# One recurrence stage of a two-block kernel: outputs by head, one score buffer, the order of a chunk

## The edit

Outputs are formed by head. Each head multiplies Sm by a 128-column stretch of V (twice the 64 that it needs) into its own 128 columns of the PSUM bank, then adds the product of the state, with 64 rows and 64 columns. Sm holds one buffer for each of the two heads of a pair instead of two. The state is 64 columns wide, and its increment goes to the tails of PSUM banks 0 and 1, beside the prefix sums. On TensorE a chunk's work is now in the order of the chunk: scores of pair 0, end sums, the next chunk's sums of pair 0, output of head 0, scores of pair 1, the next chunk's sums of pair 1, outputs of heads 1 to 3, state sum. The merge waits for the output that last read the head's buffer. One cleared region is dropped.

```diff
--- before.py
+++ after.py
@@ -2673,7 +2673,9 @@
 
             def end_sums(i):
 
-                pe.wait_ge(*S["decayed"](2 * i + 2))
+                if i >= 1:
+                    pe.wait_ge(*S["state_new"](i))
+                    pe.wait_ge(*S["decayed"](2 * i + 2))
                 for fb in range(2):
                     mm = pe.matmul(ps[:, fb, TW:BANK], c["gt"], LF[:, i, fb * P:(fb + 1) * P], start=True, stop=True)
                 mm.then_inc(*S["end_sums"].inc())
@@ -2701,50 +2703,48 @@
                         else:
                             score(e, all_, all_, v - 1, qk[r, 2 + fb, ch], qk[r, fb, ch]).then_inc(*S["scored"].inc())
 
-            def outputs(i, fb):
-                if fb == 0:
-                    pe.wait_ge(*S["state_new"](i))
-                pe.wait_ge(*S["masked"](4 * place(i - 1, fb)))
-                pe.matmul(ps[:, 3, fb * P:(fb + 1) * P], Qt[:, i % 2, fb, LEVELS, :], st[:, fb, :], start=True, stop=False,
-                          skip_group_check=True)
-                for h in range(2 * fb, 2 * fb + 2):
-                    for half in range(2):
-                        mm = pe.matmul(ps[:, 3, h * HD:(h + 1) * HD], Sm[:, fb, h % 2, half, :], Vh[:, i, h * HD:(h + 1) * HD],
-                                       start=False, stop=(half == 1), skip_group_check=True)
-                mm.then_inc(*S["o_ready"].inc())
-
-            def state_sum(i):
-                pe.wait_ge(*S["kend_ready"](i + 1))
-                for fb in range(2):
-                    for half in range(2):
-                        r, at = slice(64 * half, 64 * half + 64), fb * P + 64 * half
-                        mm = pe.matmul(ps[r, 3, 2 * P + at:2 * P + at + HD], kend[:, at:at + 64], Vh[:, i, at:at + HD],
-                                       start=True, stop=True, skip_group_check=True)
-                mm.then_inc(*S["state_sum"].inc())
+            def outputs(i, h):
+                fb, r = h // 2, slice(64 * (h % 2), 64 * (h % 2) + 64)
+                j = (i - 1) * HGH + h
+                pe.wait_ge(*S["masked"](4 * ((i - 1) * 2 + fb) + 3 + h % 2))
+                for half in range(2):
+                    pe.matmul(ps[:, 3, h * P:h * P + WIDE], Sm[:, h % 2, half, :], Vh[:, i, h * HD:h * HD + WIDE],
+                              start=(half == 0), stop=False, skip_group_check=True)
+                if j >= 1:
+                    pe.wait_ge(*S["o_ready"](j))
+                pe.matmul(ps[:, 3, h * P:h * P + HD], Qt[r, i % 2, fb, LEVELS, :], st[r, fb, :], start=False, stop=True,
+                          skip_group_check=True).then_inc(*S["o_ready"].inc())
 
             sums(0, 0)
             sums(0, 1)
-            end_sums(0)
-            pe.wait_ge(*S["end_decayed"](1))
-            sums(1, 0)
-            sums(1, 1)
-            scores(1, 0)
-            end_sums(1)
-            pe.wait_ge(*S["state_zero"](3))
-            state_sum(0)
-            for i in range(1, n):
+            for i in range(n):
+                if i >= 1:
+                    scores(i, 0)
+                else:
+                    pe.wait_ge(*S["decayed"](2))
+                end_sums(i)
                 if i + 1 < n:
                     pe.wait_ge(*S["end_decayed"](i + 1))
                     sums(i + 1, 0)
-                scores(i, 1)
+                if i >= 2:
+                    pe.wait_ge(*S["o_used"](i - 1))
+                if i >= 1:
+                    outputs(i, 0)
+                    scores(i, 1)
                 if i + 1 < n:
                     sums(i + 1, 1)
-                outputs(i, 0)
+                if i >= 1:
+                    for h in range(1, HGH):
+                        outputs(i, h)
+                pe.wait_ge(*S["kend_ready"](i + 1))
                 if i + 1 < n:
-                    scores(i + 1, 0)
-                    end_sums(i + 1)
-                outputs(i, 1)
-                state_sum(i)
+                    pe.wait_ge(*S["decayed"](2 * i + 4))
+                for fb in range(2):
+                    for half in range(2):
+                        at = fb * P + 64 * half
+                        mm = pe.matmul(ps[64 * half:64 * half + 64, fb, TW:TW + HD], kend[:, at:at + 64], Vh[:, i, at:at + HD],
+                                       start=True, stop=True)
+                mm.then_inc(*S["state_sum"].inc())
 
         @block.scalar
         def _(act):
@@ -2787,7 +2787,6 @@
 
         @block.vector
         def _(dve):
-            sums_at = ps[:, 3, 2 * P:BANK]
             masks = c["pairs"].bitcast(mybir.dt.int32).rearrange("p (v n) -> p v n", v=LEVELS)
 
             def q_levels(i, fb):
@@ -2796,7 +2795,7 @@
                 dve.wait_ge(*S["decayed"](2 * i + fb + 1))
                 if i >= 1:
                     if i >= 3:
-                        dve.wait_ge(*S["o_ready"](place(i - 3, fb)))
+                        dve.wait_ge(*S["o_ready"](HGH * (i - 2)))
                     dve.tensor_tensor(Qt[:, i % 2, fb, :, :], EX[:, fb, 0:LEVELS + 1, :],
                                       spread(qk[:, fb, ch], [P, LEVELS + 1, P], 1), ALU.mult)
                 dve.tensor_copy(dec[:, i % 2, fb:fb + 1], EX[:, fb, LEVELS, P - 1:P]).then_inc(*S["q_levels"].inc())
@@ -2810,11 +2809,11 @@
                         tile = (e, v % 2)
                         if v == 0:
                             dve.wait_ge(*S["scored"](j + e + 1))
-                            if i >= 2:
-                                dve.wait_ge(*S["o_ready"](place(i - 2, fb)))
+                            if j + e >= 2:
+                                dve.wait_ge(*S["o_ready"](j + e - 1))
                         if tile in last:
                             dve.wait_ge(*S["dve"](last[tile]))
-                        ins = dve.copy_predicated(Sm[:, fb, e, v % 2, :], masks[:, v, :], ps[:, 4 + 2 * e + v // 4, v % 4 * P:(v % 4 + 1) * P])
+                        ins = dve.copy_predicated(Sm[:, e, v % 2, :], masks[:, v, :], ps[:, 4 + 2 * e + v // 4, v % 4 * P:(v % 4 + 1) * P])
                         if v < LEVELS - 2:
                             ins.then_inc(*S["dve"].inc())
                             last[tile] = S["dve"].sent
@@ -2823,8 +2822,7 @@
 
             dve.memset(Sm[:], 0.0).then_inc(*S["state_zero"].inc())
             dve.memset(st[:], 0.0).then_inc(*S["state_zero"].inc())
-            dve.memset(sums_at, 0.0).then_inc(*S["state_zero"].inc())
-            dve.wait_ge(*S["state_zero"](3))
+            dve.wait_ge(*S["state_zero"](2))
             q_levels(0, 0)
             q_levels(0, 1)
             for i in range(n):
@@ -2833,14 +2831,15 @@
                         merge(i, fb)
                     if i + 1 < n:
                         q_levels(i + 1, fb)
+                if i >= 1:
+                    dve.wait_ge(*S["o_ready"](HGH * i))
+                    dve.tensor_copy(OH[:, i - 1, :].rearrange("p (h d) -> p h d", h=HGH),
+                                    ps[:, 3, :].rearrange("p (h d) -> p h d", h=HGH)[:, :, 0:HD]).then_inc(*S["o_used"].inc())
                 dve.wait_ge(*S["q_levels"](place(i, 1)))
                 dve.wait_ge(*S["state_sum"](i + 1))
-                if i >= 1:
-                    dve.wait_ge(*S["o_ready"](place(i - 1, 1)))
-                    dve.tensor_copy(OH[:, i - 1, :], ps[:, 3, 0:2 * P])
                 for fb in range(2):
                     ins = dve.scalar_tensor_tensor(out=st[:, fb, :], in0=st[:, fb, :], scalar=dec[:, i % 2, fb:fb + 1],
-                                                   in1=sums_at[:, fb * P:(fb + 1) * P], op0=ALU.mult, op1=ALU.add)
+                                                   in1=ps[:, fb, TW:TW + HD], op0=ALU.mult, op1=ALU.add)
                 ins.then_inc(*S["state_new"].inc())
                 dve.wait_ge(*S["state_new"](i + 1))
     pr.end()
@@ -3133,7 +3132,7 @@
                     stage_hg(pr, qk, Kt, LF, V, OH, c, {
                         "EX": sv("EX", P, 2, LEVELS + 2, P), "Qt": Qt, "Kl": Kl,
                         "decay": sv("decay", P, 2, 2), "EE": sv("EE", P, 256), "kend": sv("kend", P, 256),
-                        "Sm": sv("Sm", P, 2, 2, 2, P), "state": sv("state", P, 2, P)})
+                        "Sm": sv("Sm", P, 2, 2, P), "state": sv("state", P, 2, HD)})
             with ExitStack() as w:
                 sw = lambda nm, *shape: w.enter_context(nc.sbuf_tensor(f"{nm}_o2", list(shape), F32))
                 stage_out(pr, list(range(XT)), Y, sw("yT", P, 2, KC, P), rows(x2), rows(x3), sw("xt", P, 2, D), sw("res", P, 2, D),
```

## The program it belongs to

```python
def step(S, inp):
    q_c, k_c, v_c, g_c = inp
    gcum = jnp.cumsum(g_c, axis=1)
    seg = gcum[:, :, None] - gcum[:, None, :]
    decay = masked_decay(seg, causal[None, :, :, None, None])
    scores = jnp.einsum('bthk,btshk,bshk->btsh', q_c, decay, k_c)
    o_intra = jnp.einsum('btsh,bshv->bthv', scores, v_c)
    o_inter = jnp.einsum('bthk,bhkv->bthv', q_c * jnp.exp(gcum), S)
    k_end = k_c * jnp.exp(gcum[:, -1:] - gcum)
    S = S * jnp.exp(gcum[:, -1])[..., None] + jnp.einsum('bshk,bshv->bhkv', k_end, v_c)
    return S, o_intra + o_inter
```

## The kernel as it stood

| | before |
|---|---|
| median of three runs | 4100.12 us (4097.14 to 4102.71) |
| the profiled execution | 4102.71 us |
| span of the profile | 4100.9 us |
| TensorE matmul busy over the span | 3832.5 us (93%) |
| VectorE busy over the span | 2018.9 us (49%) |
| recurrence stage, from the span's start | about 3000 to 3126 us |
| TensorE busy, 3055 to 3070 us | 13.03 of 15 us, granted clock 1.00 |
| VectorE busy, 3055 to 3070 us | 11.60 of 15 us |

### Profiler output for the unedited kernel

The page is one execution under the profiler, slowest core; times in us unless marked ns, Lnnn a source line. Parts: engine busy times, 40 slices in busy tenths (PEclk is TensorE's granted clock), DMA queues, the critical chain, the costliest instruction groups (busy, mean ns, idle before and its releaser), DMA issues. The chain is left out here.

```text
span 4100.9 us, 50380 instructions
## 1 busy us (share of the span) xinstructions
PE 3832.5 (93%) x19168; PEld 2359.9 (58%) x19168; DVE 2018.9 (49%) x4126; ACT 1284.0 (31%) x2388; POOL 698.2 (17%) x868
## 2 busy tenths in 40 slices
PE   5999998999999999899999899999878999999998
PEld 3655556755644655477565446666455488448843
DVE  3377455632533477456334312554355444664465
ACT  3244325523512344255244112442632211001100
POOL 2400230011003200500200010113032000430043
PEclk8999999999999999899999999999998999999999
DMA  4101240001021110100011301000000222452244
GB/s 177 44 19 37 102 150 17 2 16 68 15 72 52 49 37 24 57 16 2 21 64 53 92 11 42 21 1 21 21 21 32 97 88 83 164 188 99 83 164 154
DMA packets 108941, 253.69 MB, mean 62 GB/s; under 512 B 5200, under 2 KB 33872, under 8 KB 108320
## 3 DMA queue, kind: packets, MB, share of 16 engines
q1 hardware_dynamic: 103056, 231.86, 16.1%
q10 hardware_dynamic: 4384, 12.58, 0.8%
q0 software_dynamic: 1264, 6.04, 0.4%
HBM read 223.20 MB, written 27.26 MB: 61 GB/s over the span
## 5 line engine op out<-in xcount | busy, mean ns | idle before, releaser
L674 PE MATMUL ps<-ring,hT 128*128 128x384 f32 (+3 forms) x2208 | 696.0, 473 | 17.2 <-PEq L268 6.1
L674 PEld LDWEIGHTS ps<-ring,hT 128*128 128x128 f32 x2208 | 397.0, 195 | 276.1 <-issue 148.5
L1086 DVE TENSOR_REDUCE stat_a<-ps 128x1 f32<-128x1280 f32 (+1 forms) x144 | 196.7, 1368 | 179.2 <-PE ps L945 179.1
L984 PE MATMUL ps<-hT,ring 128*128 128x512 f32 (+1 forms) x640 | 280.2, 551 | 0.0
L1598 PE MATMUL ps<-ring,YT 128*128 128x512 f32 x576 | 250.2, 592 | 1.3 <-PEq L1363 1.3
L1026 ACT ACTIVATE YT<-ps,stat_a 128x1280 f32<-128x1280 f32 (+1 forms) x144 | 177.5, 1233 | 199.7 <-DVE stat_a L1086 197.7
L1962 ACT ACTIVATE hid<-hid 128x1024 f32<-128x1024 f32 x32 | 33.8, 1057 | 549.5 <-DVE hid L2042 549.5
L1982 POOL TENSOR_TENSOR Wd<-ring 128x512 f32<-128x512 f32 x64 | 84.9, 1327 | 678.2 <-DMA ring<-in_w_down 608.3
L1940 PE MATMUL ps<-Wd,const 128*128 128x512 f32 x384 | 185.9, 593 | 0.1
L1598 PEld LDWEIGHTS ps<-ring,YT 128*128 128x128 f32 x576 | 108.1, 190 | 131.4 <-issue 131.4
L1919 PE MATMUL ps<-Hc,Wu 128*128 128x256 f32 x768 | 171.0, 379 | 0.0
(11 more groups left out here) (452 smaller groups left out, 6829.7 us busy)
## 6 DMA issues: line engine op xcount, KB each, us to landing
ring<-in_w_down SPq DMA_DIRECT2D x32, 2048.0 KB, 7.9
ring<-in_w_up SPq DMA_DIRECT2D x16, 2048.0 KB, 8.1
ring<-in_w_in SPq DMA_DIRECT2D x14, 2048.0 KB, 7.9
adaw_b<-in_w_ada SPq DMA_DIRECT2D x16, 1024.0 KB, 5.1
ring<-in_w_out SPq DMA_DIRECT2D x6, 2048.0 KB, 8.0
ring<-in_w_in SPq DMA_DIRECT2D x6, 1536.0 KB, 7.4
x<-res SPq DMA_DIRECT2D x18, 512.0 KB, 2.9
gates<-const SPq DMA_DIRECT2D x32, 256.0 KB, 2.1
```

Source lines behind the costliest of these rows:

```text
L674: mm = pe.matmul(ps[:, n % 2, 0:hi - lo], hT[:, k, t * P:(t + 1) * P], w[:, k, lo:hi], start=(k == 0), stop=(k == KC - 1))
L984: mm = pe.matmul(ps[:, GB, 0:hi - lo], pr.view(i0 + c)[:, k, b % 4 * P:(b % 4 + 1) * P], hT[:, k, lo:hi], start=(k == 0), stop=(k == KC - 1))
L1086: dve.tensor_reduce(st[:, i % 4, m:m + 1], scored_at(i, m), AX, ALU.max, negate=True)\
```

## Timing with the edit

Change in run time: +0.86%.

The changed kernel takes 4135.7 us (median; 4129.21 to 4137.45) beside 4098.63 us for the kernel before in the same runs: a ratio of 1.0086, 95% interval 1.0068 to 1.0103. It is slower by about 35 us.

What follows compares the result with a forecast made beforehand. The bound was the recurrence stage's chain alternating between TensorE and VectorE: 15.7 us a period against 13.98, 12 us over seven chunks. Less 2 us for the last chunk, plus 1 us for the first: +11 us, 4111 us, range 4102 to 4119.

Steps and rivals of the forecast that it cites:

- The direction and the wait: Recurrence stage: slower, 0.66 chance by over 0.2%; merge of heads 2 and 3 (2.86 us) waits for head 1's buffer.
- The gain that the prediction named: Recurrence stage: copy and state update leave the stretch between the first scores and their merge; no separate size given.
- the granted clock: TensorE in the recurrence stage: more idle time could lower its clock, lengthening the range's upper side; no size given.
- the outputs of the heads: TensorE, each chunk: 0.65 us for head 0 and for head 1, 1.3 us for the last two heads.
- VectorE's start: Second merge, each chunk: 0.2 us to wake VectorE after head 1's output of 0.65 us.
- The wait for the end decay: TensorE, each chunk: an added wait, about 1.2 us from the scores' end to the next prefix sums.
- The shorter last chunk: End of the recurrence stage: the last chunk has no sums to wait behind and saves 2 us.
- The first period: Start of the recurrence stage: the first chunk lacks a gap it had skipped before and costs 1 us.
- The rival: Second merge not held by head 1's buffer: period about 13.0 us, kernel 4092 us; faster by over 0.2%: chance 0.07.

## Looking back

### Why the prediction was wrong

The main cause of the measured outcome: the change leaves heads 0 and 2, and heads 1 and 3, one buffer of merged scores between them, and the output of head 1 that frees the second one stands behind 2 us of other work in TensorE's queue. With the second buffer put back and all else as changed, the kernel took 4091.1 us, 0.9978 of the kernel before, where the whole change took 1.0086. The shared buffer put into the kernel before, with nothing else of the change, took 4137.8 us, ratio 1.0094. With one buffer, but head 1's output issued ahead of the second pair's scores, the changed kernel took 4101.9 us, ratio 1.0009.

The stage's +34.3 us is a sum of three parts, each the difference between two profiled stages, one execution of each kernel. "Stall filled" is the changed kernel with ten matmuls, whose result nobody uses, in the stretch of each chunk where TensorE waits for the merge; "second buffer back" is the changed kernel with two buffers.

| part | stages compared, us | us |
|---|---|---|
| the held merge | stall filled 162.98 less second buffer back 140.69 | +22.3 |
| the half clock that the idle stretch brings | as changed 181.46 less stall filled 162.98 | +18.5 |
| all the rest of the change | second buffer back 140.69 less before 147.20 | -6.5 |

Of the 22.3 us, 19.0 us lie in the seven full periods (115.26 less 96.29 us), where both kernels have a clock of 1.00. The other 3.3 us lie in the end of the stage, where both run at half clock for a part and the fill itself took 4.43 us; they are no clean price of the wait. Of the -6.5 us, about 3.1 us are two dips of the clock that the profiled execution of the kernel before has and this one has not. Which part of the change brings the rest was not tried.

**The direction and the wait: right.** The prediction said that the merge of heads 2 and 3 would wait for head 1's output behind the second prefix sums. It does: 2.71 us of VectorE waiting in each of the seven periods, then 2.63 us of idle TensorE. With that stretch filled by other matmuls, which leaves the wait in place, the kernel took 4113.6 us, ratio 1.0038, inside the predicted range of 4102 to 4119 us. The gain that the prediction named is there too: the copy of the outputs and the update of the state no longer stand between the first pair's scores and their merge, which starts 0.1 us behind them (3075.39 us) instead of 3.2 us (3055.46 us before).

**The step that failed: the granted clock.** The prediction summed every passage at the full clock, 15.7 us a period (one chunk, from the first pair's scores to the next), and mentioned the clock only as a reason for a longer upper side, without a price. Its range ended at 4119 us; the kernel took 4135.7 us. The half clock cost 18.5 us, more than the whole loss that was predicted (11 us). The rows to price it stood in the trace of before. There TensorE is idle for 1.96 us in five of the seven periods (1.49 and 2.33 us in the other two), and behind one such stretch, which ended at 3028.7 us, the clock was 0.50 from 3030.5 to 3033.9 us, behind another from 3102.2 to 3105.6 us. The windows of 1 us of the kernel before (stretch, length, busy time of PE, PEld, DVE, ACT and POOL, the granted clock, DMA share, GB/s):

```profile
3030.00:3031.00 1.00, 1.00 (x18) 1.00 (x16) 1.00 (x1) 0.00 (x0) 0.12 (x1) 0.74 0.00 0
3031.00:3032.00 1.00, 1.00 (x5) 0.55 (x4) 0.90 (x6) 0.00 (x0) 0.00 (x0) 0.50 0.00 0
...
3033.00:3034.00 1.00, 1.00 (x3) 0.44 (x3) 1.00 (x7) 0.00 (x0) 0.00 (x0) 0.55 0.00 0
```

The two periods that hold these dips took 15.53 us each, three undisturbed ones 13.97 or 13.98 us: about 1.55 us a dip. In the changed kernel, with 2.63 us of idle time, there is a dip behind every one of the eight stalls, and the clock is at half for 3.4 us at least and for 10.2 us behind two of them. Such a dip costs more than before: the seven periods took 17.7 us longer than with the stall filled, 2.5 us each. Even with the price of before at hand the sum would have come out short, by about 1.55 us times eight, 12 us, instead of 18.5 us.

The Trainium skill, "TensorE: Matmul & The Clock Gate", Part 1, says that the throttled state is the default and that activity releases it; its table has two states, at 1.2 and 2.4 GHz. The traces of this stage agree: the granted clock is 0.50 or 1.00, values between are windows that hold a change, and adding twenty passes of useless work to each chunk made the kernel about 20 us faster (ratio to before 1.0038 instead of 1.0086).

**A term that was too small: the outputs of the heads.** The prediction gave 0.65 us for each head, 1.3 us for the last two, from the passes of the output matmuls before, which have 64 columns (eight in 1.00 us). Four of a head's six passes now have 128 columns. The last two heads take 1.00 us each: head 2's passes start at 3069.11 and the state sum's at 3071.11 us. Four passes with 128 columns take 0.64 us up to the state's matmul, whose weight load starts with it at 3069.75 us instead of ahead of it (before: load 3048.54, matmul 3048.86 us). What part the wait on the semaphore between them has in this was not tried. With 0.7 us here and 0.2 us more up to VectorE's start (1.07 us from head 1's first pass at 3065.51 us to the merge at 3066.58 us, where the sum had 0.85 us), 15.7 becomes 16.6 us. At the full clock, with the stall filled, the period was 16.47 us.

**The rest of the sum.** The wait for the end decay was priced right: 1.2 us from the scores' end to the next sums, 1.18 us in the trace (3075.23 to 3076.41). The shorter last chunk saved 3.7 us with the second buffer back (29.54 against 25.88 us up to the next stage) where the sum had 2 us. As changed, the half clock and the stall ate that: 30.01 us. The first period before was 12.51 us, 1.5 us shorter than an undisturbed one, and that was lost (the sum had 1 us); 0.6 us more up to the first scores (18.53 against 17.90 us) were not in the sum. All terms but this half clock together were 5 us short: the stage with the stall filled took 15.8 us more than before, the prediction had 11 us.

**The rival.** The prediction gave 4092 us for the case that the merge was not held. With the second buffer back the kernel took 4091.1 us. That agreement is partly luck: the period was 13.76 us and not 13.0 us, and the difference is made up in the main by the shorter end and by the clock, which was 1.00 throughout the seven periods instead of 0.97 before.

What stays open is why the stalls of the changed kernel are followed by 3.4, 6.8 or 10.2 us at half clock. The length of one idle stretch alone does not decide it: in the kernel before, 1.96 us lowered the clock behind two of five such stretches, 2.33 us did not, and with the shared buffer put into that kernel, which adds a stall of 3.12 us to each chunk, it fell behind all five stretches of 1.96 us.

### What to carry to other kernels

Before a double buffer is dropped, find the instruction that frees the single one and count what stands ahead of it in its engine's queue: here the second prefix sums (2.05 us) stood ahead of head 1's output, and moving that output ahead of the scores, with nothing else changed, brought the time from 1.0086 back to 1.0009 of before. An idle stretch of TensorE in a loop is to be priced twice, once by its length and once by the rows of the same loop that ran at half clock behind an idle stretch; where such rows exist, the second price is a term of the sum and not a footnote of the range. Here that price, 12 us, would still have been too low, since a longer stall brought more dips and longer ones. And when a change bundles several edits, its worst part can hide a gain: without the shared buffer the change took 0.9978 of the time before.

### What was unexpected in the hardware

A stall of 2.6 us in a period of 19.0 us, with TensorE busy for 111 of 133 us, was enough to hold the mean granted clock at 0.84 over seven periods. In six of eight cases the clock fell not in the stall but after its end, when matmuls ran again (stall until 3069.1, fall at about 3071.5 us); behind the sixth and the seventh stall, with the clock at half for longer, it had fallen 0.8 us before TensorE went on. Ten matmuls of 128x128x128 in the stall, 2.50 us of work that nobody uses, held the clock at 1.00 in the seven periods and saved 18.5 us in a stage of 181 us.
